# The last group's decayed arrays, spread out into the recurrence

**Profile.** The page is one execution under the profiler, slowest core; times in us unless marked ns, Lnnn a source line. Parts: engine busy times, 40 slices in busy tenths (PEclk is TensorE's granted clock), DMA queues, the critical chain, the costliest instruction groups (busy, mean ns, idle before and its releaser), DMA issues.

```text
span 2716.0 us, 40182 instructions
## 1 busy us (share of the span) xinstructions
PE 2489.6 (92%) x12868; PEld 2086.0 (77%) x12868; DVE 1919.9 (71%) x2764; ACT 1652.5 (61%) x2798; POOL 708.3 (26%) x693
## 2 busy tenths in 40 slices
PE   6999999997687788898699969999999999998998
PEld 5887887886576677777688858888888888876886
DVE  3475756656376789889434469999999999995452
ACT  4657658465222678778322238888888888884441
POOL 0243343434312456556100020000000000002332
PEclk9999999998899899999899969999999999998999
DMA  5578687866778805500443263446464666114442
GB/s 183 190 201 258 218 244 229 222 220 207 239 264 246 167 13 121 120 10 13 177 155 133 101 232 132 168 149 247 168 227 152 243 244 247 62 39 155 148 136 89
DMA packets 206728, 459.61 MB, mean 169 GB/s; under 512 B 15744, under 2 KB 76288, under 8 KB 202240
## 3 DMA queue, kind: packets, MB, share of 16 engines
q1 hardware_dynamic: 139040, 291.05, 31.7%
q0 software_dynamic: 67552, 166.82, 20.5%
HBM read 328.25 MB, written 129.57 MB: 169 GB/s over the span
## 4 chain that ended last, share of the span: by engine, by line
PE 48%; DVE 1%; issue 1%; ACT 0%; DMA 0%; POOL 0%; SPq 0%; ACTq 0%; DVEq 0%; POOLq 0%
PE out_psM L1911 7%; PE moe_psG L2297 3%; PE moe_psG L2299 3%; PE moe_psY L2297 3%; PE moe_psY L2299 3%; PE moe_psY L2298 3%; PE moe_psG L2298 3%; PE moe_psU L2299 3%; PE moe_psU L2297 3%; PE moe_psU L2298 3%; PE ple_psG L2650 2%; PE ple_psG L2652 2%; PE ple_psG L2651 2%; PE moe_psT L2291 1%; PE out_psL L1930 1%; PE moe_psH L2329 1%
## 5 line engine op out<-in xcount | busy, mean ns | idle before, releaser
L2217 DVE TENSOR_TENSOR moe_wl<-moe_w,keep_wh 128x1024 fp32r<-128x1024 f32 x564 | 656.6, 1222 | 46.4 <-ACT keep_wh L2143 46.0
L2143 ACT ACTIVATE keep_wh<-moe_w 128x1024 fp32r (+1 forms) x564 | 565.3, 1053 | 62.4 <-PE moe_psU L2299 34.8
L1254 POOL TENSOR_SCALAR att_pr<-att_pr,att_coef 128x512 f32<-128x512 f32 (+3 forms) x160 | 236.5, 1490 | 153.2 <-DVE att_coef L1367 110.8
L832 PE MATMUL in_psM<-in_whi,in_hhi 128*128 128x512 f32 x640 | 257.9, 403 | 8.0 <-DVE in_wlo L673 6.1
L832 PE MATMUL in_psM<-in_wlo,in_hhi 128*128 128x512 f32 x640 | 253.2, 396 | 0.0
L832 PE MATMUL in_psM<-in_whi,in_hlo 128*128 128x512 f32 x640 | 253.0, 395 | 0.0
L673 DVE TENSOR_TENSOR in_wlo<-in_wraw,in_whi 128x2048 fp32r<-128x2048 f32 (+1 forms) x64 | 146.6, 2290 | 126.2 <-ACT in_whi L539 126.2
L1278 ACT ACTIVATE att_pr<-att_psS,att_nm 128x512 f32<-128x512 f32 (+3 forms) x320 | 196.2, 620 | 48.0 <-DVE att_nm L1344 45.7
L1344 DVE TENSOR_REDUCE att_nm<-att_psS 128x2 f32<-128x1024 f32 (+3 forms) x160 | 169.8, 1062 | 45.3 <-PE att_psS L1445 29.6
L1442 PE MATMUL att_psS<-att_khi,att_qs 128*128 128x512 f32 (+3 forms) x320 | 138.6, 433 | 42.9 <-ACT att_pr L1278 39.5
L2114 POOL DMA_INDIRECT moe_x<-xn_rows,keep_xidx x47 | 49.7, 1058 | 484.0 <-PE moe_psT L2291 473.1
(11 more groups left out here) (328 smaller groups left out, 6170.1 us busy)
## 6 DMA issues: line engine op xcount, KB each, us to landing
in_wraw<-w_in SPq DMA_DIRECT2D x48, 1024.0 KB, 7.1
moe_w<-w_gate SPq DMA_DIRECT2D x16, 2048.0 KB, 10.5
moe_w<-w_up SPq DMA_DIRECT2D x16, 2048.0 KB, 15.4
moe_w<-w_down SPq DMA_DIRECT2D x16, 2048.0 KB, 21.1
decayed<-in_o POOLq DMA_DIRECT2D x16, 1796.0 KB, 9.0
rec_qk<-decayed SPq DMA_DIRECT2D x16, 1796.0 KB, 8.6
y_rows<-moe_y POOLq DMA_DIRECT2D x47, 512.0 KB, 4.4
tok<-in_st POOLq DMA_DIRECT2D x48, 256.0 KB, 4.9
```

Source lines behind the costliest of these rows:

```text
L832: last = pe.matmul(out_, l, r, start=(k == 0 and i == 0), stop=(k == KD - 1 and i == 2))
L1254: pool.tensor_scalar(pr1[:, G % 3, cut], pr1[:, G % 3, cut], coef[:, G % 2, 1, j:j + 1], None, ALU.mult).then_inc(scaled, 1)
L2143: act.activation(wh[:, ring(t, n)], raw(n, slot), ACT.Copy).then_inc(wh_ok, 1)
L2217: dve.tensor_tensor(wl[:, ring(t, n)], raw(n, slot), wh[:, ring(t, n)].bitcast(F32), ALU.subtract).then_inc(wl_ok, 1)
```

**Timings so far.**

| what | value |
|---|---|
| median of three runs | 2723.74 us |
| profiled execution's own time | 2717.73 us |
| span of its profile | 2716.0 us |
| TensorE busy (matmuls) | 2489.6 us, 92% |
| VectorE busy | 1919.9 us, 71% |
| ScalarE busy | 1652.5 us, 61% |
| GpSimd busy | 708.3 us, 26% |
| mean granted TensorE clock | 0.971 |

**Task.**

```python
hn = rms_norm(h, mix_norm[i])
z = hn @ w_in[i]                                   # (2048, 1024) @ (1024, 3584)
zq, zf, zi, zg, dq, dk, dv = jnp.split(z, SPLITS, axis=-1)
o_hgrn = hgrn2_mixer(zq, zf, zi, zg, ...)
o_diff = diff_attention(dq, dk, dv, ...)

def hgrn2_mixer(zq, zf, zi, zg, lb, out_gain):     # 4 heads of 128, chunks of 64
    q = silu(zq); forget = lb + (1 - lb) * sigmoid(zf)
    log_f = log(max(forget, 1e-6)); k = (1 - lb) * sigmoid(-zf)
    def chunk_step(state, inp):
        cum = cumsum(lfc, axis=2)
        o = einsum(qc * exp(cum), state) + einsum(causal, decayed scores, vc)
        state = exp(last) * state + einsum(kc * exp(last - cum), vc)
    ...
    return rms_norm(o, out_gain) * silu(zg)

def diff_attention(zq, zk, zv, ...):               # 4 heads, q and k normalised
    weights = softmax(q1 k1) - lam * softmax(q2 k2)
    return rms_norm(weights @ v) * (1 - lam_init)
```

**Change tried.** The last group's units get the same spacing as all others, so that their phases run over the end of the projection: what is left is done by every engine behind its work of the recurrence's tiles 0 to 6, two slots to a tile. The recurrence's memsets go from GpSimd, where they followed the units, to VectorE, and TensorE waits for them only before its first output. The first loads of attention go from tiles 9, 12, 13 and 14 to tiles 3 to 11, and v is loaded in four parts.

```diff
+    def load_v_part(sp, h, q):
+        rows, c0 = slice(q * 4 * P, (q + 1) * 4 * P), 4 * HW + h * P
+        sp.dma_start(front.v[h][:, q * 4:(q + 1) * 4], tok[rows, c0:c0 + P].rearrange("(t p) c -> p t c", p=P)).then_inc(front.v_in[h], 16)
...
     for u in range(NU):
         g, h = divmod(u, NH)
-        begin, spread = (g * NGRP + 12 + 7 * h, 7) if g < NG - 1 else (g * NGRP + 12 + 3.25 * h, 3.25)
         for p in range(9):
-            phase_at[u, p] = int(begin + p * spread / 7)
+            phase_at[u, p] = g * NGRP + 12 + 7 * h + p
...
-    final = max(max(phases), max(items)) + 1
+    final = max(items) + 1
...
+            def late(t):          # the same on SyncE, GpSimd, ScalarE and VectorE
+                for n in range(final + 2 * t, final + 2 * t + 2):
+                    for u, p in phases.get(n, []):
+                        phase(u, p)
...
@@ recurrence, sync
-                if t == 9:
+                front.late_loads(t)
+                if t == 4:
                     front.load_constants(sp)
-                if t == 12:
                     front.all_stored(sp)
-                    front.load_v(sp, 0)
+                if 8 <= t < 12:
+                    front.load_v_part(sp, 0, t - 8)
@@ recurrence, gpsimd
             front.products_done(pool)
-            front.units_done(pool)
-            pool.memset(sT[:], 0.0).then_inc(init, 1)
-            pool.memset(state[:, 1], 0.0).then_inc(init, 1)
-            pool.memset(eps[:], EPS).then_inc(init, 1)
...
                     store(t - 2)
+                front.late_pool(t)
                 if t == 2:
                     front.all_stored(pool)
-                if 12 <= t < 15:
-                    for k in (range(6), range(3), range(3, 6))[t - 12]:
-                        front.load_qk(pool, 0, k, slice(0, CK) if t == 12 else slice(CK, S), front.qk_first if t == 12 else front.qk_in[0])
+                if 3 <= t < 6:
+                    for k in range(2):
+                        front.load_qk(pool, 0, (t - 3) * 2 + k, slice(0, CK), front.qk_first)
+                if 6 <= t < 12:
+                    front.load_qk(pool, 0, t - 6, slice(CK, S), front.qk_in[0])
@@ recurrence, scalar and vector: late_act(t) and late_dve(t) at the end of step t
             front.products_done(dve)
+            dve.memset(eps[:], EPS).then_inc(init, 1)
+            dve.memset(state[:, 1], 0.0).then_inc(init, 1)
+            dve.memset(sT[:], 0.0).then_inc(init, 1)
@@ recurrence, tensor
             pe.wait_ge(ident_in_, 16)
-            pe.wait_ge(init, 3)
...
+                if t == 0:
+                    pe.wait_ge(init, 3)
```

More of the change, by code:

```diff
@@ L160, in prepare_constants @@
         dve.memset(front.lamvec[:, 0:1], 1.0).then_inc(gain_ok, 1)
+    front.load_v_part = load_v_part
     front.load_constants, front.load_v, front.load_qk, front.prepare_constants = load_constants, load_v, load_qk, prepare_constants
@@ L226, in project_in @@
             items.setdefault(n + later, []).append((stage, v))
-    final = max(max(phases), max(items)) + 1
+    final = max(items) + 1
+    last = max(phases) + 1
     with ExitStack() as stack:
@@ L307, in all_stored, with units_out @@
                 eng.wait_ge(qk_out[k], 32 * len(item_at) // 2)
+        def units_out(eng):
             eng.wait_ge(a["parts_out"], 16 * NU)
@@ L338, in products_done @@
             eng.wait_ge(c["qlo_ok"], len(item_at))
[L340 to L345, removed]
         front.all_stored, front.x_done, front.weights_done, front.decayed_out = all_stored, x_done, weights_done, decayed_out
-        front.rows_out, front.products_done, front.units_done = rows_out, products_done, units_done
+        front.rows_out, front.products_done, front.units_out = rows_out, products_done, units_out
         def slot_free(eng, e):
@@ L439, in _ @@
                         load_unit(u)
+            def late(t):
+                for n in range(final + 2 * t, final + 2 * t + 2):
+                    for u, p in phases.get(n, []):
+                        if p == 0:
+                            load_unit(u)
+            front.late_loads = late
         @block.gpsimd
@@ L501, in _, with late @@
                     phase(u, p)
+            def late(t):
+                for n in range(final + 2 * t, final + 2 * t + 2):
+                    for u, p in phases.get(n, []):
+                        phase(u, p)
+            front.late_pool = late
         @block.scalar
@@ L647, in _, with late @@
                     phase(u, p)
+            def late(t):
+                for n in range(final + 2 * t, final + 2 * t + 2):
+                    for u, p in phases.get(n, []):
+                        phase(u, p)
+            front.late_act = late
         @block.vector
@@ L784, in _, with late @@
                     phase(u, p)
+            def late(t):
+                for n in range(final + 2 * t, final + 2 * t + 2):
+                    for u, p in phases.get(n, []):
+                        phase(u, p)
+            front.late_dve = late
         @block.tensor
@@ L956, in _ @@
                     load_v(t + 1)
-                if t == 9:
+                front.late_loads(t)
+                if t == 4:
                     front.load_constants(sp)
-                if t == 12:
                     front.all_stored(sp)
-                    front.load_v(sp, 0)
+                if 8 <= t < 12:
+                    front.load_v_part(sp, 0, t - 8)
         @block.gpsimd
         def _(pool):
-            front.products_done(pool)
-            front.units_done(pool)
-            pool.memset(sT[:], 0.0).then_inc(init, 1)
-            pool.memset(state[:, 1], 0.0).then_inc(init, 1)
-            pool.memset(eps[:], EPS).then_inc(init, 1)
             pool.wait_ge(gain_in, 16)
@@ L996, in _ @@
             front.products_done(act)
-            act.wait_ge(init, 3)
+            act.wait_ge(init, 1)
             def copies(t):
@@ L1036, in _ @@
                     rstd(t - 1)
+                front.late_act(t)
         @block.vector
@@ L1113, in _ @@
                     advance(t)
+                front.late_dve(t)
         @block.tensor
@@ L1260, in _ @@
             front.arrays_done(act)
+            front.units_out(act)
             act.wait_ge(eps_set, 1)
@@ L1461, in times_values @@
                 if i == 0:
-                    pe.wait_ge(v_in[h], 16)
+                    pe.wait_ge(v_in[h], 64 if h == 0 else 16)
                 pe.wait_ge(wT_ok, n + 1)
```

**Forecast.** TensorE was taken to set the pace, starved by waits where the change acts. The terms 34 + 9 - 13 - 3 gave 27 us faster, from about 2720 to 2693 us, range 2676 to 2710 us.

**After the run.** New time over old: 0.9983, so close to no change.

The changed kernel takes 2716.17 us (median of 20 runs) against 2720.98 us for the kernel before on the same chip (20 runs): a ratio of 0.9983, 95% interval 0.9975 to 0.9990. That is 4.8 us, where 27 were forecast. The profiled execution took 2716.04 us, its span is 2713.9 us, the mean granted clock 0.970. One execution of 10398.64 us, of a kernel further down (attention's first loads put back), counts as slow and stands in no ratio here.

The account below looks back on a forecast made before the run.

Parts of the forecast that it names:

- DMA traffic: In tiles 0 to 6 the additional arrays raise a DMA share that stands at 0.74: 3 us lost.
- The projection's end: From 620 to 720 us, both waits removed and the last group spaced like earlier ones: TensorE about 40 us earlier, 34 net.
- the boundary: Between projection and recurrence, the first recurrence tile's arrays load behind the units' own traffic: some 6 us lost.
- VectorE's extra work in tiles 0 to 6: One and a half to two units move there, about 7 us each on VectorE: about 13 us, all counted as lost.
- Attention's loads: They leave tiles 12 to 14 at the recurrence's end, where TensorE was busy 23.24 of 40 us: 9 us gained.
- The rival that was named: Units' stores and loads saturate the DMA in tiles 0 to 6, about 6 us more per tile: about 2735 us; slower 0.03.

**Why the prediction was wrong.**

It forecast 27 us faster, 2693 us; 4.8 us came (2716.17 against 2720.98 us). The direction was right, the size was not. The forecast added up four terms: 34 us gained by the start of the recurrence, 9 us at its end, 13 us lost to the moved work in tiles 0 to 6, and 3 us to more DMA traffic. In the traces TensorE's first product of attention comes 3.5 us earlier than before, and this is made up of 33.05 us gained by the start of the recurrence, 28.9 us lost in tiles 0 to 6 (forecast: 16) and 0.7 us lost behind them (forecast: 9 gained). So three of the four terms failed, and 12.9 us of the shortfall lie in tiles 0 to 6, 9.7 us behind them.

The main cause is the order of instructions in the engines' queues. Work of the last units (a unit is the decayed q and k arrays of one head and 512 tokens, made in phases on several engines) stood waiting in front of instructions of the recurrence that had nothing to wait for. With all work and data kept and two of these orders changed, the kernel took 2699.98 against 2720.19 us, a ratio of 0.9931 [0.9905, 0.9958] in place of 0.9983.

**The projection's end: right in sum, by luck in its parts.** The forecast was that TensorE would be through this stretch about 40 us earlier and lose 6 at the boundary, 34 in all. The first product of the recurrence comes 33.05 us earlier (686.77 against 719.82 us). But 46 us were gained, 31.9 by the projection's last product and 14.1 as the wait for the memsets went, and 13.0 were lost to a new wait at the boundary: two misses of 6 and 7 us that cancel.

**VectorE's extra work in tiles 0 to 6: right in amount, wrong in price.** All 13 us of it were counted as lost time. VectorE spent 14.4 us on the units between the recurrence's first product and tile 7. But the one tile that holds 4.0 us of such work and no long wait takes 10.7 us in place of 10.3 us, also with the transfers of q, k and results left out for the last two units. In the kernel before VectorE was busy 7.21 of that tile's 10.28 us, as it waits there for ScalarE, and the added work filled the idle time. Only this tile shows the price by itself.

**What was lost to order in its place.** The sum had 6 us at the boundary for it and nothing in tiles 0 to 6, where it counted VectorE's busy time and 3 us of DMA. Three places show it. Tile 0's arrays were issued behind a unit's load that had stood 26 us in SyncE's queue: 13.0 us of waiting ahead of the first product, then 5.0 us for tile 1's arrays. The next unit's loads blocked the same queue in tile 2, which bunched the loads behind them: 6.35 us of waiting for v in tile 4; with that unit alone one tile later no wait for v was longer than 2.5 us. ScalarE waited 5.84 us for a scan at the end of VectorE's step: 4.88 us for TensorE in tile 5. With the recurrence's first loads issued ahead of the first of these loads, and the last unit three slots (one and a half tiles) later, these waits went; 5.2 us for VectorE stayed ahead of the first product. That is the run of 0.9931: about 14 of the 22 us that were missing (7 to 21 by its interval). With the first loads alone moved the ratio was 0.9944 [0.9927, 0.9961].

That order was all of it is not shown. With both orders changed 21.3 us were still lost between the first product and tile 7: 9.8 us of it in tile 2, to a wait of 7.84 us that by the timelines hangs in the same manner on GpSimd's queue, and 6.6 in tile 6, where a VectorE instruction took 2.98 us in place of 0.69 beside one of GpSimd's. Neither was taken away in a run.

**DMA traffic: counted at 3 us, too little.** The DMA share from 740 to 840 us rose from 0.74 to 1.01. With the last three units' stores cut from 1.8 to 0.5 MB (which leaves out a part of the results) the waits of tiles 1 and 8 fell from 4.98 to 2.66 us and from 5.03 to 1.53 us and that in tile 4 from 6.35 to 4.60 us, while those ahead of the first product (12.87 us) and in tile 5 (4.88 us) stayed. The ratio was 0.9951 [0.9934, 0.9968], 8.7 us better than the changed kernel. By their intervals the times do not tell whether order or bytes cost more; the waits that stayed tell that fewer bytes do not remove them. The Trainium skill, "DMA: Bandwidth & Descriptors", section "Issuing engines are not separate DMA queues", says that transfers run on the same 16 engines and interleave whichever engine started them; this trace agrees, since the stores are GpSimd's and the loads that came earlier once they were cut (tile 1's wait 2.66 in place of 4.98 us) are SyncE's.

**Attention's loads: 9 us forecast at the recurrence's end, nothing came.** The prediction looked only at the place that they left. Between tile 7 and attention's first product the kernel before needs 107.8 us and the changed one 108.5. What is gained from tile 14 on, 9.4 us, is lost in tile 8, where these loads now meet the last unit's store (7.5 us), and in tiles 10 and 13 (1.1 and 1.5 us). With these loads alone put back to tiles 9 to 14 the ratio was 0.9984, as good as unchanged.

**The rival that was named,** a DMA as full as at the recurrence's end and 6 us lost in each of tiles 0 to 6, came about in part: tiles 0, 1, 4 and 5 lost 6.9, 5.0, 8.7 and 7.6 us, tile 5 to ScalarE's queue and not to the DMA, and tiles 2, 3 and 6 lost 0.4 us or less.

**What to carry to other kernels.**

When work is moved into a later stage, ask of every queue that it passes through (the DMA issuer's above all) what will stand behind it while it waits: here 4.0 us of moved work cost 0.4 us where its engine had been idle, and a load in the wrong place of a queue a wait of 13.0 us. Issue the next stage's first loads ahead of anything that waits for the stage before, and put a producer and its consumer on another engine into different steps. When transfers move away from a crowded place, price the place that they move to.

**What was not expected of the hardware.**

A wait of about 5 us cost TensorE more than its length. After the 6.35 us in tile 4 the eight products of the recurrence's state update took 2.05 us against 1.13 us in undisturbed tiles, and pairs of the next products 0.63 us against 0.39 us. The granted clock was 0.50 from 746.5 to 751 us, the lower of its two levels (1.2 GHz), and likewise from 764 to 768 us behind the wait in tile 5; after that the old rate returned. Tiles 4, 5 and 8 lost 8.7, 7.6 and 7.5 us to waits of 6.35, 4.88 and 5.03 us, so 2.4 to 2.7 us came on top of each. In tiles 5 and 8, 0.5 and 1.1 us of this are a longer wait for VectorE at the tile's end.
